# Decayed-score products of gated linear attention, divided in four parts between wide products

## The chip, the cores and the metric

The kernel runs on the 8 cores of one Trainium2 chip, one program on all of them. Every core computes 128 of the 1024 output rows and talks to no other core. The metric is the device time of the slowest core in microseconds (us), median of several executions. The profile shows the slowest core of one execution, here core 1.

## The reference

A decoder block over 1024 tokens of width 1024, in float32. Cut to what matters here:

```python
h = rmsnorm(x, norm1_g)
aq, ak, av, gq, gk, gv, gr, glr, ga, gb = split(h @ w_in)
attn_out = dilated_attention_mixer(aq, ak, av)               # 3 groups of 4 heads
log_a = log_sigmoid(glr @ w_gate_lr + b_gate) / 16           # 4 heads x 128 keys
o_gla = gla_chunked(gq, gk, gv, log_a)                       # gated linear attention
gla_out = rmsnorm(o_gla, gla_norm_g) * silu(gr)
mix = sigmoid(ga) * (attn_out @ w_branch_a) + sigmoid(gb) * (gla_out @ w_branch_b)
x = x + mix @ w_out
x = x + (silu(g) * u) @ w_ffn_down ; return rmsnorm(x)       # g, u = rmsnorm(x) @ w_ffn_in
```

The kernel computes the linear attention of its own 128 query tokens as scores. A score of query i and key j of a head is q_i . k_j, with every key channel multiplied by exp of the sum of `log_a` from j to i. The scores of all heads (`at_hi`, `at_lo`) then multiply x, and that result multiplies the weights of gv.

## The kernel before

**Work and order.** Each engine has its instructions written out by hand in one order, and semaphores tie them together. All weights come as 512 KB units in the order of a plan (`PLAN`). For each unit SyncE issues the load (`raw`), ScalarE rounds it to `whi` (`round_until`, L1033), VectorE forms the rest `wlo` (`split_until`, L1390), and TensorE multiplies three times in a reduced float32 format. `round_until(n)` and `split_until(n)` go on up to unit n, and `ahead(name)` goes three units past the last unit of a name. A unit has one of six early slots until the last gate unit; a load waits until the unit that was in its slot is multiplied.

**The stretch that is changed.** For the heads 0 to 3 the keys of the linear attention are multiplied (`gk0` to `gk3`, one unit each, eight steps k of six products with 512 columns, L629). Then come eight gate units of 128 tokens (`gr0`, `gr1`, `ga0`, `ga1`, four units of six products each, L583 to L585), and then the product of the scores with x (`scores_times_x`, L911) and with the values' weights (`times_values`, L924). Between them stand:

- `gate_logits(h)` (L786), two products that give the logits of head h's decay in banks 0 and 1. `gr0` writes bank 0 and therefore waits for `z_read` to reach 4, that is until ScalarE has read the logits of head 3.
- `decayed_scores(h)` (L829 to L842), sixteen small float32 products with 16 to 128 columns into banks 6 and 7. Its last one raises `at_done`. It waits for `gla_scaled` and `levels_scaled` (the keys and queries with their decays, from VectorE and GpSimd) and for `at_ready` and `own_kept` of the head before, which free the two banks.

**What hangs on `at_done` of a head h.** ScalarE: `round_scores(h)` (`at_hi`, L1226 and L1230) and the decays of the next heads (`decays_of_keys`, L1210 to L1212, and `decays_of_queries`, L1218 and L1219). VectorE: `keep_causal(h)` (L1637), `split_scores(h)` (`at_lo`, L1643 and L1648, which raises `at_ready` twice) and the scaling by the decays (`decay_keys`, L1606 to L1610, and `decay_queries`, L1617 to L1628). GpSimd: `level_keys` of the next head. ScalarE's order for the later heads is: `round_scores(1)`, `decays_of_keys(2)`, `decays_of_queries(2)`, one unit, `soft_gate(3)`. `soft_gate(h)` is L1191 and L1195, which read the logits (the second raises `z_read`), and L1197 and L1199, which raise `soft_ready`. VectorE's `log_decays(h)` (L1577 to L1596) needs `soft_ready`. `scores_times_x(0)` waits for `at_ready` to reach 8, all scores of all heads. So do the loads into the late slots.

**The attention's end.** `turn_attention` (L640) transposes the attention's result into bank 3. ScalarE rounds it (L1255), VectorE splits it (L1665, `attn_split`), and `gk2`, which writes banks 2 and 3, waits for that.

Of the kernel before, what the change touches and what calls it, by code (L numbers as in the profile page):

```python
# [30 lines left out]
P = 128  # L31
# [3 lines left out]
HALF = 512  # L35
STEP = 4
SUB = S // STEP
# [129 lines left out]
def block_program(nc):  # L167
# [25 lines left out]
    with ExitStack() as ctx:  # L193
# [376 lines left out]
        def _(pe):  # L570
# [246 lines left out]
            def decayed_scores(h):  # L817

                m = h % 2
                pe.wait_ge(gla_scaled, h + 1)
                pe.wait_ge(levels_scaled, h + 1)
                if h >= 1:

                    pe.wait_ge(at_ready, 2 * h - 1)
                    pe.wait_ge(own_kept, h)
                for t in range(4):
                    pe.matmul(ps[:, 6, t * P:(t + 1) * P], k_end[m][:, t * P:(t + 1) * P], q_l0[:, :],  # L829
                              start=True, stop=True)  # L830
                for t in range(4):
                    pe.matmul(ps[:, 7, t * P + 32 * t:t * P + 32 * t + 32], k_mid[m][:, t * P:(t + 1) * P],
                              q_mid[:, 32 * t:32 * t + 32], start=True, stop=True)
                    q = 32 * t + OWN_CH
                    pe.matmul(ps[0:CH, 7, t * P + q:t * P + q + OWN_CH],
                              k_end[m][:, HALF + t * P:HALF + t * P + CH], q_beg[:, q:q + OWN_CH],
                              start=True, stop=True)
                for blk in range(2):
                    at = 2 * blk * P + 64 * blk + 32
                    pe.matmul(ps[:, 7, at:at + 32], k_l2[:, blk, :], q_l2[:, blk, :], start=True, stop=True)  # L840
                for t in range(2):
                    mm = pe.matmul(ps[:, 7, t * P + 64:(t + 1) * P], k_l1[:, t * P:(t + 1) * P], q_l1[:, :],  # L842
                                   start=True, stop=True)
                mm.then_inc(at_done, 1)
# [33 lines left out]
            gla_keys(1, {1: logits_after_keys, 5: turn_attention})  # L878
            decayed_scores(0)
# [3 lines left out]
            decayed_scores(1)  # L883

            pe.wait_ge(gk_read, 2)
            gla_keys(3, {1: lambda: gate_logits(3)})
            decayed_scores(2)
            pe.wait_ge(z_read, HEADS)
            own("gr0", 0)
            own("gr1", 1)  # L890

            pe.wait_ge(gk_read, 3)
            own("ga0", 2)
            decayed_scores(3)
            own("ga1", 3)


# [1017 lines left out]
```

## Time and profile before

| | |
|---|---|
| median of 3 runs | 478.6 us (477.7 to 479.04) |
| the profiled execution: time | 476.5 us |
| its span, core 1 (the slowest) | 474.5 us |
| spans of the eight cores | 465.2 to 474.5 us |
| TensorE busy | 440.4 us, 93% of the span |
| VectorE busy | 336.7 us, 71% |
| ScalarE busy | 310.4 us, 65% |
| mean granted TensorE clock, core 1 | 0.972 |

Busy times are those of the profiled core. The clock is the share of full speed (2.4 GHz) that TensorE was granted, so 0.5 is 1.2 GHz. TensorE is the engine that does most; what matters is where it waits or runs at the lower clock.

### The profile page before, as it was taken

What the parts mean: (1) busy time and instruction counts of PE and PEld (TensorE: products, weight loads), DVE (VectorE), ACT (ScalarE), POOL (GpSimd) and SP (SyncE); (2) the same over time, 40 slices, a digit from 0 to 9 for tenths busy, and PEclk for the clock granted to TensorE, in tenths of its full rate; (3) what the DMA queues carried; (4) which work ended last, traced back from release to release, by engine and by line L of the source; (5) the groups of instructions that cost most, each with busy time, mean ns of one, the idle gap of its engine ahead of it and who ended that gap; (6) DMA issues with size and microseconds to landing.
All of it is one profiled execution on the core that took longest, in us unless ns stands there. A gap on an engine that the chain in (4) does not pass through costs nothing.

```text
span 474.5 us, 5789 instructions; the slowest of 8 cores (465.2 to 474.5 us)
## 1 busy us (share of the span) xinstructions
PE 440.4 (93%) x2216; PEld 369.9 (78%) x2216; DVE 336.7 (71%) x424; ACT 310.4 (65%) x429; POOL 55.3 (12%) x80
## 2 busy tenths in 40 slices
PE   2969999799999999999995998999999899999994
PEld 2948997689977779888873887888867678888882
DVE  2558668970169285677679765755599999989874
ACT  4564768868721946647947754745667788778773
POOL 1100003504600004141232200000000000000000
PEclk9979999999999999988988899999999999999998
DMA  7999939847511211011055679997899999999961
GB/s 211 284 335 334 318 138 320 287 158 241 183 51 50 80 54 50 13 62 46 3 142 221 222 229 303 340 349 278 260 294 316 334 295 337 342 339 311 325 267 44
DMA packets 29403, 103.99 MB, mean 219 GB/s; under 512 B 3616, under 2 KB 3744, under 8 KB 29376
## 3 DMA queue, kind: packets, MB, share of 16 engines
q1 hardware_dynamic: 27504, 97.66, 62.9%
q10 hardware_dynamic: 1152, 4.19, 2.7%
q0 software_dynamic: 720, 1.77, 1.2%
q8 instruction: 17, 0.28, 0.3%
q14 instruction: 10, 0.08, 0.1%
HBM read 103.09 MB, written 0.52 MB: 218 GB/s over the span
## 4 chain that ended last, share of the span: by engine, by line
PE 65%; DVE 22%; DMA 8%; ACT 3%; SPq 2%; issue 1%; DVEq 0%; ACTq 0%
PE ps L629 18%; DVE wlo L1390 11%; PE ps L583 7%; PE ps L585 6%; PE ps L584 6%; PE ps L911 6%; DMA raw<-wstream 4%; DMA x_sub<-xtok 4%; PE ps L924 2%; PE ps L608 2%; PE ps L607 2%; PE ps L606 2%; PE ps L1000 2%; PE ps L640 2%; PE ps L1002 2%; PE ps L1001 2%
## 5 line engine op out<-in xcount | busy, mean ns | idle before, releaser
L1390 DVE TENSOR_TENSOR wlo<-raw,whi 128x1024 fp32r<-128x1024 f32 x170 | 205.7, 1254 | 46.4 <-ACT whi L1033 45.8
L1033 ACT ACTIVATE whi<-raw 128x1024 fp32r<-128x1024 f32 x170 | 170.1, 1054 | 32.7 <-DMA raw<-wstream 31.9
L583 PE MATMUL ps<-wlo,h_hi 128*128 128x512 f32 x168 | 69.9, 416 | 13.5 <-DVE wlo L1390 13.5
L584 PE MATMUL ps<-whi,h_hi 128*128 128x512 f32 x168 | 68.0, 405 | 0.0
L585 PE MATMUL ps<-whi,h_lo 128*128 128x512 f32 x168 | 67.9, 404 | 0.0
L583 PEld LDWEIGHTS ps<-wlo,h_hi 128*128 128x128 f32 x168 | 33.2, 198 | 23.7 <-DVE wlo L1390 16.7
L585 PEld LDWEIGHTS ps<-whi,h_lo 128*128 128x128 f32 x168 | 33.0, 197 | 7.4
L584 PEld LDWEIGHTS ps<-whi,h_hi 128*128 128x128 f32 x168 | 33.3, 198 | 6.4
L629 PE MATMUL ps<-ht_lo,whi 128*128 128x512 f32 (+3 forms) x128 | 37.4, 374 | 0.0
L629 PE MATMUL ps<-ht_hi,whi 128*128 128x512 f32 (+3 forms) x128 | 36.0, 363 | 0.0
L629 PE MATMUL ps<-ht_hi,wlo 128*128 128x512 f32 (+3 forms) x128 | 36.0, 363 | 0.0
L466 POOL TENSOR_TENSOR ht_lo<-xt_raw,ht_hi 128x1024 fp32r<-128x1024 f32 x8 | 20.8, 2598 | 81.1 <-ACT ht_hi L1071 81.1
L629 PEld LDWEIGHTS ps<-ht_hi,whi 128*128 128x128 f32 x128 | 23.4, 193 | 3.6
L629 PEld LDWEIGHTS ps<-ht_hi,wlo 128*128 128x128 f32 x128 | 23.4, 193 | 3.5
L629 PEld LDWEIGHTS ps<-ht_lo,whi 128*128 128x128 f32 x128 | 23.3, 197 | 2.9
L911 PE MATMUL ps<-at_hi,wlo 128*128 128x512 f32 (+1 forms) x64 | 22.8, 356 | 0.0
L911 PE MATMUL ps<-at_hi,whi 128*128 128x512 f32 (+1 forms) x64 | 22.8, 355 | 0.0
L911 PE MATMUL ps<-at_lo,whi 128*128 128x512 f32 (+1 forms) x64 | 22.4, 350 | 0.0
L1000 PE MATMUL ps<-wlo,hid_hi 128*128 128x512 f32 x44 | 18.2, 413 | 0.7 <-DVE hid_lo L1780 0.7
L1298 ACT ACTIVATE ah_hi<-ps,vecs 128x512 fp32r<-128x512 f32 x8 | 5.5, 685 | 20.3 <-PE ps L911 20.3
L1002 PE MATMUL ps<-whi,hid_lo 128*128 128x512 f32 x44 | 17.2, 392 | 0.0
L1001 PE MATMUL ps<-whi,hid_hi 128*128 128x512 f32 x44 | 17.2, 391 | 0.0
(267 smaller groups left out, 831.3 us busy)
## 6 DMA issues: line engine op xcount, KB each, us to landing
raw<-wstream SPq DMA_DIRECT2D x162, 512.0 KB, 7.3
xt_raw<-xt SPq DMA_DIRECT2D x8, 512.0 KB, 9.8
x_all<-xtok ACTq DMA_DIRECT2D x8, 512.0 KB, 4.9
raw<-xblk SPq DMA_DIRECT2D x8, 512.0 KB, 9.2
x_raw<-x3t SPq DMA_DIRECT2D x4, 256.0 KB, 8.0
x_sub<-xtok SPq DMA_DIRECT2D x2, 512.0 KB, 16.3
x<-xtok SPq DMA_DIRECT2D x1, 512.0 KB, 12.4
gain_sb<-gain SPq DMA_DIRECT2D x1, 512.0 KB, 13.9
```

Of the source, the lines that this page charges most:

```text
L466: pool.tensor_tensor(ht_lo[:, c, :], xt_raw[:, c, :], ht_hi[:, c, :].bitcast(F32), ALU.subtract)\
L583: pe.matmul(dst, x_hi[:, k, :], w_lo[:, kk, :], start=first, stop=False)
L584: pe.matmul(dst, x_hi[:, k, :], w_hi[:, kk, :], start=False, stop=False)
L585: mm = pe.matmul(dst, x_lo[:, k, :], w_hi[:, kk, :], start=False, stop=last)
L606: pe.matmul(bank(b), x_hi(k, t), w_lo[:, kk, :], start=(k == 0), stop=False)
L629: mm = pe.matmul(flat[:, at:at + m], a[:, kk, cols], x(k, at - h * width, m), start=at // HALF not in opened, stop=(k == KC - 1 and a is w ...
L911: mm = pe.matmul(dst[:, :, q:P], a[:, t, :], s[:, t, :, q:P], start=(t == 0 and s is at_lo), stop=(t == KC - 1 and a is x_lo), skip_group_ ...
L1000: pe.matmul(bank(4 + half), x_hi, w_lo[:, kk, :], start=first, stop=False)
L1001: pe.matmul(bank(4 + half), x_hi, w_hi[:, kk, :], start=False, stop=False)
L1002: mm = pe.matmul(bank(4 + half), x_lo, w_hi[:, kk, :], start=False, stop=last)
L1033: act.activation(whi[SLOT[u]][:, :], raw[SLOT[u]][:, :], ACT.Copy).then_inc(rounded, 1)
L1390: dve.tensor_tensor(wlo[s][:, :], raw[s][:, :], whi[s][:, :].bitcast(F32), ALU.subtract)\
```

## The change

The function `decayed_scores(h)` becomes `decayed_part(h, part)`: part 0 is the four products with 128 columns and holds all the waits, parts 1 and 2 are four products each with 32 and 16 columns, part 3 is the last four and raises `at_done`. The parts of head 0 now stand after steps 3 to 6 of `gk1`, those of head 1 after steps 2 to 5 of `gk3` (no longer between `gk2` and `gk3`), those of head 2 after the four units of `gr1` (no longer before `gr0`), and those of head 3 after the four units of `ga1` (no longer before `ga1`). `turn_attention` moves from step 5 to step 7 of `gk1`, and `gate_logits(3)` from step 1 to step 0 of `gk3`. ScalarE and VectorE take `decays_of_keys(3)` and `decay_keys(3)` ahead of the scores of head 2. The number of instructions is the same on each engine.

```diff
-            gla_keys(1, {1: logits_after_keys, 5: turn_attention})
-            decayed_scores(0)
+            gla_keys(1, {1: logits_after_keys, 7: turn_attention, **decayed(0, 3)})
 
             pe.wait_ge(attn_split, 1)
             gla_keys(2, {1: lambda: gate_logits(2)})
-            decayed_scores(1)
 
             pe.wait_ge(gk_read, 2)
-            gla_keys(3, {1: lambda: gate_logits(3)})
-            decayed_scores(2)
+            gla_keys(3, {0: lambda: gate_logits(3), **decayed(1, 2)})
             pe.wait_ge(z_read, HEADS)
             own("gr0", 0)
-            own("gr1", 1)
+            for j in range(4):
+                token_unit("gr1", j, bank(1), h3_hi[:, :, P:SUB], h3_lo[:, :, P:SUB])
+                decayed_part(2, j)
 
             pe.wait_ge(gk_read, 3)
             own("ga0", 2)
-            decayed_scores(3)
-            own("ga1", 3)
+            for j in range(4):
+                token_unit("ga1", j, bank(3), h3_hi[:, :, P:SUB], h3_lo[:, :, P:SUB])
+                decayed_part(3, j)
...
             soft_gate(3)
-            round_until(FIRST["gr1"] + 1)
-            round_scores(2)
             round_until(LAST["gr1"])
             decays_of_keys(3)
+            round_scores(2)
             decays_of_queries(3)
             round_until(FIRST["ga0"])
...
             split_until(FIRST["gk2"] + GLA_AHEAD)
+            log_decays(3)
+            split_until(LAST["gr1"])
+            decay_keys(3)
             keep_causal(2)
-            log_decays(3)
-            split_until(FIRST["gr1"] + 2)
             split_scores(2)
-            decay_keys(3)
             decay_queries(3)
             ahead("gr0")
             ahead("gr1")
```

The first place is TensorE from the end of `gk3` to the first unit of `gr0`, where `wlo_71` is that unit. Before:

```order
L829 MATMUL ps<-q_l_149,k_end_133 128x128 [waits at_ready,own_kept,levels_scaled,gla_scaled]
...
L832 MATMUL ps<-q_mid,k_mid_135 128x32
L835 MATMUL ps<-q_beg,k_end_133 64x16
L840 MATMUL ps<-q_l_151,k_l_146 128x32 x2
L842 MATMUL ps<-q_l_150,k_l_145 128x64 x2
L583 MATMUL ps<-wlo_71,h_hi 128x512 [waits split,z_read]
```

In the change, from part 3 of head 1 (whose `at_done` is the second) on:

```order
L841 MATMUL ps<-q_l_151,k_l_146 128x32 x2
L843 MATMUL ps<-q_l_150,k_l_145 128x64 x2
L629 MATMUL ps<-ht_lo,whi_94 128x512 x2
L629 MATMUL ps<-ht_hi,whi_94 128x512 x2
L629 MATMUL ps<-ht_hi,wlo_76 128x512 x2
...
L583 MATMUL ps<-wlo_71,h_hi 128x512 [waits split,z_read]
```

Before, all of `gk3` and the sixteen products of head 2 stood between the `at_done` of head 1 and the wait for `z_read`; now twelve products of two steps of `gk3` do.

The second place is ScalarE in the change, from `round_scores(1)` to the decays of head 3. The order up to `soft_gate(3)` is that of before, with five more in the line numbers; `whi_93` is the first unit of `gr1`.

```order
L1231 ACTIVATE at_hi<-ps,stats 128x128 [waits at_done]
...
L1215 ACTIVATE stats<-stats 128x32 [waits at_done,sums_ready,diffs_ready]
...
L1223 ACTIVATE q_mid<-log_a 128x128 [waits at_done]
L1224 ACTIVATE q_beg<-b_cum 128x128
L1038 ACTIVATE whi_92<-raw_56 128x1024 [waits loaded3]
L1196 ACTIVATE soft<-ps,vecs 128x1024 [waits k_decayed,z_done]
L1200 ACTIVATE log_a<-ps,vecs 128x1024 [waits q_decayed]
```

Nothing moved here, but the first of these rows waits for an `at_done` that TensorE now raises inside `gk3`.

The third place is VectorE in the change, between the units of `gr1` and the first unit of `ga0` (`wlo_73`, the last row):

```order
L1610 TENSOR_TENSOR k_end_134<-ps,k_end_134 128x1024 [waits k_decayed,multiplied]
L1611 TENSOR_TENSOR k_mid_136<-ps,k_mid_136 128x512
L1614 TENSOR_TENSOR k_end_134<-k_end_134,vecs 128x512 [waits dve_chain]
L1641 COPY_PREDICATED at_own<-gla_mask,ps 128x512 [waits at_rounded,at_done]
L1647 SCALAR_TENSOR_TENSOR at_lo<-ps,stats,at_hi 128x128 [waits at_rounded]
L1652 SCALAR_TENSOR_TENSOR at_lo<-at_own,stats,at_hi 128x128 [waits at_rounded]
...
L1621 SCALAR_TENSOR_TENSOR q_mid<-gq_t,q_mid 128x128 [waits dve_chain,q_decayed]
...
L1394 TENSOR_TENSOR wlo_73<-raw_55,whi_91 128x1024 [waits rounded]
```

Before, the same piece, where `wlo_72` is the last unit of `gr1`:

```order
L1643 SCALAR_TENSOR_TENSOR at_lo<-ps,stats,at_hi 128x128 [waits at_rounded]
L1648 SCALAR_TENSOR_TENSOR at_lo<-at_own,stats,at_hi 128x128 [waits at_rounded]
...
L1606 TENSOR_TENSOR k_end_134<-ps,k_end_134 128x1024 [waits k_decayed,multiplied]
...
L1617 SCALAR_TENSOR_TENSOR q_mid<-gq_t,q_mid 128x128 [waits dve_chain,q_decayed]
...
L1390 TENSOR_TENSOR wlo_72<-raw_54,whi_90 128x1024 [waits rounded]
L1390 TENSOR_TENSOR wlo_73<-raw_55,whi_91 128x1024 [waits rounded]
```

The last unit of `gr1` moved ahead of this work. The wait for the `at_done` of head 2, raised now after that last unit, stands ahead of the first unit of `ga0`.

## Rows read from the trace of the kernel before

**Rows 1.** TensorE in order of time: start, length, line, count, wait before it.

```profile
29.82 0.79 PE L583 MATMUL ps<-wlo,h_hi 128*128 128x512 f32 x1 [3.55 <-DVE wlo L1390]
...
222.98 1.20 PE L629 MATMUL ps<-ht_lo,whi 128*128 128x512 f32 x2
...
235.93 1.05 PE L829 MATMUL ps<-q_l,k_end 128*128 128x128 f32 x8
...
239.91 0.78 PE L583 MATMUL ps<-wlo,h_hi 128*128 128x512 f32 x1
...
258.06 0.79 PE L583 MATMUL ps<-wlo,h_hi 128*128 128x512 f32 x1 [5.66 <-DVE wlo L1390]
...
271.57 0.48 PE L583 MATMUL ps<-wlo,h_hi 128*128 128x512 f32 x1
...
277.14 0.39 PE L911 MATMUL ps<-at_lo,whi 128*128 128x512 f32 x1
...
288.53 0.36 PE L924 MATMUL ps<-wlo,ah_hi 128*128 128x256 f32 x1 [1.98 <-DVE ah_lo L1695]
```

**Rows 2.** Busy time by stretch: length, engines, granted clock, DMA share and GB/s.

```profile
206.00:210.30 4.30, 4.30 (x15) 3.41 (x14) 2.02 (x3) 3.82 (x9) 0.43 (x3) 0.64 0.01 2
...
223.00:227.30 4.30, 4.30 (x15) 3.41 (x15) 4.27 (x10) 2.09 (x8) 3.03 (x9) 0.63 0.00 0
...
239.90:243.00 3.10, 3.10 (x9) 2.48 (x9) 2.68 (x3) 2.76 (x9) 0.00 (x0) 0.50 0.00 0
...
258.00:263.30 5.30, 5.24 (x12) 4.13 (x13) 4.02 (x5) 2.28 (x3) 1.45 (x1) 0.50 0.23 52
...
267.60:271.60 4.00, 4.00 (x34) 3.69 (x33) 1.84 (x2) 3.32 (x4) 0.00 (x0) 1.00 0.86 314
...
29.80:35.20 5.40, 5.38 (x13) 4.26 (x14) 3.99 (x4) 3.17 (x3) 0.00 (x0) 0.52 1.00 332
```

**Rows 3.** ScalarE and VectorE in order of time, after the attention's transposes.

```profile
200.67 0.58 ACT L1255 ACTIVATE attn_hi<-ps 128x512 fp32r<-128x512 f32 x1
...
204.99 0.68 DVE L1665 TENSOR_TENSOR attn_lo<-ps,attn_hi 128x512 fp32r<-128x512 f32 x1
```

**Rows 4.** ScalarE in order of time, decays of head 2 and gate of head 3.

```profile
227.54 0.21 ACT L1210 ACTIVATE stats<-stats 128x32 f32<-128x32 f32 x1
...
229.77 1.05 ACT L1033 ACTIVATE whi<-raw 128x1024 fp32r<-128x1024 f32 x1
230.72 1.09 ACT L1191 ACTIVATE soft<-ps,vecs 128x1024 f32<-128x1024 f32 x1
231.71 1.10 ACT L1195 ACTIVATE log_a<-ps,vecs 128x1024 f32<-128x1024 f32 x1
...
235.07 1.15 ACT L1199 ACTIVATE soft<-soft,stats 128x1024 f32<-128x1024 f32 x1
```

**Rows 5.** VectorE in order of time, decays of head 3 and the units around them.

```profile
240.82 1.21 DVE L1577 SCALAR_TENSOR_TENSOR log_a<-log_a,soft 128x1024 f32<-128x1024 f32 x1
...
246.44 2.35 DVE L1390 TENSOR_TENSOR wlo<-raw,whi 128x1024 fp32r<-128x1024 f32 x2
...
250.60 1.12 DVE L1643 SCALAR_TENSOR_TENSOR at_lo<-ps,stats,at_hi 128x128 fp32r<-128x128 f32 x4
...
255.21 0.51 DVE L1617 SCALAR_TENSOR_TENSOR q_mid<-gq_t,q_mid 128x128 f32<-128x128 f32 x1
...
256.79 4.62 DVE L1390 TENSOR_TENSOR wlo<-raw,whi 128x1024 fp32r<-128x1024 f32 x4
```

**Rows 6.** ScalarE and VectorE in order of time, scores of head 3.

```profile
271.80 1.14 ACT L1226 ACTIVATE at_hi<-ps,stats 128x128 fp32r<-128x128 f32 x4 [0.85 <-PE ps L842]
272.90 1.28 ACT L1230 ACTIVATE at_hi<-at_own,stats 128x128 fp32r<-128x128 f32 x4
...
274.22 1.14 DVE L1648 SCALAR_TENSOR_TENSOR at_lo<-at_own,stats,at_hi 128x128 fp32r<-128x128 f32 x4
275.28 2.35 DVE L1390 TENSOR_TENSOR wlo<-raw,whi 128x1024 fp32r<-128x1024 f32 x2
```

More of the change, by code:

```diff
@@ L815, in all_lo, with decayed_part @@
                 return ht_lo[:, k, first:first + width]
-            def decayed_scores(h):
+            def decayed_part(h, part):
                 m = h % 2
[L822 to L844, printed above, removed]
@@ new lines, in decayed_part @@
+                if part == 0:
+                    pe.wait_ge(gla_scaled, h + 1)
+                    pe.wait_ge(levels_scaled, h + 1)
+                    if h >= 1:
+                        pe.wait_ge(at_ready, 2 * h - 1)
+                        pe.wait_ge(own_kept, h)
+                    for t in range(4):
+                        pe.matmul(ps[:, 6, t * P:(t + 1) * P], k_end[m][:, t * P:(t + 1) * P], q_l0[:, :],
+                                  start=True, stop=True)
+                elif part < 3:
+                    for t in (2 * part - 2, 2 * part - 1):
+                        pe.matmul(ps[:, 7, t * P + 32 * t:t * P + 32 * t + 32], k_mid[m][:, t * P:(t + 1) * P],
+                                  q_mid[:, 32 * t:32 * t + 32], start=True, stop=True)
+                        q = 32 * t + OWN_CH
+                        pe.matmul(ps[0:CH, 7, t * P + q:t * P + q + OWN_CH],
+                                  k_end[m][:, HALF + t * P:HALF + t * P + CH], q_beg[:, q:q + OWN_CH],
+                                  start=True, stop=True)
+                else:
+                    for blk in range(2):
+                        at = 2 * blk * P + 64 * blk + 32
+                        pe.matmul(ps[:, 7, at:at + 32], k_l2[:, blk, :], q_l2[:, blk, :], start=True, stop=True)
+                    for t in range(2):
+                        mm = pe.matmul(ps[:, 7, t * P + 64:(t + 1) * P], k_l1[:, t * P:(t + 1) * P], q_l1[:, :],
+                                       start=True, stop=True)
+                    mm.then_inc(at_done, 1)
@@ L846, in turn_near_probs, with decayed @@
+            def decayed(h, first_k):
+                return {first_k + part: lambda part=part: decayed_part(h, part) for part in range(4)}
             def turn_near_probs():
```

## The prediction

> **What bounds the kernel now.** I read the page first: TensorE does most of the work, so I looked for where it waits or runs at 1.2 GHz. Then I read TensorE in order of time from the keys of the linear attention to the scores' product with x [rows 1]. It is nearly gapless there. One long wait stands out, 5.66 us ahead of the last unit of gr1, and a short one of 1.98 us ahead of the first product with the values' weights. The stretches by granted clock are the third view [rows 2]. After the decayed scores of heads 0, 1 and 2 the wide products run at the lower clock for about 3 us each time: 4.30 us at 0.64, 4.30 us at 0.63, 3.10 us at 0.50. Length times (1 - clock) is the time lost: 1.55, 1.6 and 1.55 us, together 4.7 us. After the 5.66 us wait it is 5.30 us at 0.50; twelve products ran there, at full clock they take 2.8 us, so 2.5 us are lost. The scores of head 3 ran at 1.00 and no slow stretch came behind them. So in this stretch some 13 us are not work: waits of 5.7 and 2.0 us, and 7.2 us of clock less what a wait would cover.
>
> The other engines I read in order of time as well [rows 3 to 6], for how long the chain is that starts at each at_done. Those chains lie beside TensorE's work today. The 5.66 us wait shows how little it takes: VectorE works 6.2 us (250.60 to 256.79) on scores and decays before it turns to the next units [rows 5].
>
> **The sum, as a timetable of core 1.** No work is added or removed. What changes is what TensorE still has to do while each chain runs. Unit prices: a unit of a gate takes 5.57/4 = 1.39 us at full clock (271.57 to 277.14); gk3 takes 12.95 us (222.98 to 235.93), less 1.6 us of clock 11.35 us, thus 0.45 for the two logits' products and 1.36 for each of eight steps; a head's decayed scores take 3.98 us (235.93 to 239.91) [rows 1, 2]. I take another 0.3 us per head for changing between narrow and wide products four times, an estimate from the first wide product behind a head's scores, which takes 0.48 where its fellows take 0.39 [rows 1].
>
> Step 1, head 0 in gk1. The same products stand between the start of gk1 and the start of gk2, so TensorE reaches gk2 at 206.0 as before. But the attention's transposes are now the last of them, and gk2 needs attn_split: rounding 0.58 and split 0.68 [rows 3], with about 0.15 of signals 1.4 us. Before, steps 6 and 7 and the scores lay over this. gk2 starts at 207.4. GpSimd too waits for these transposes ahead of its sums for head 1, so the decays of head 1 come some 4 us later; their user, the scores of head 1, moves back by more than a whole gk2, so this costs nothing unless it grows past that cover.
>
> Step 2, the clock in gk2 and gk3. No narrow products stand right ahead of either. I take both at full clock: gk2 11.4, to 218.8. In gk3 the last part of head 1 comes behind six steps: 6 x 1.36 + 0.45 + 3.98 + 0.3 = 12.9, so at_done of head 1 is at 231.7 and gk3 ends 2.7 later at 234.4. Gain so far: scores of head 2 aside, before stood at 235.9, so 1.5 us.
>
> Step 3, a new wait ahead of gr0. gr0 writes bank 0 and waits until ScalarE has read the logits of head 3. ScalarE is in order, and ahead of that read stands round_scores(1), which now waits until 231.7. Then come 0.2 + 2.3 (both halves of the rounding, 271.80 to 272.90 and 1.28 less overlap [rows 6]), decays of head 2 2.23 (227.54 to 229.77), a unit 0.95, and the two reads 0.99 and 1.0 [rows 4]: 7.65 us. z_read comes at 239.4; TensorE has 2.7 us of work for it and waits 4.9 us. gr0 starts at 239.4, where before it started at 239.91, but with the scores of head 2 still to do.
>
> Step 4, a wait ahead of gr1. soft_ready follows z_read by 3.5 us (232.7 to the end of L1199 at 236.2 [rows 4]), 242.9; log_decays(3) takes 5.6 (240.82 to 246.44) and the split of gr1's first unit 1.2 [rows 5]: 249.7. gr0 takes 5.6 at full clock; after 4.9 us of waiting I add the 2.5 us of the slow start, to 247.5. So gr1 starts at 249.8 after 2.3 us. The slow start is hidden here.
>
> Step 5, gr1 with head 2: 5.6 + 3.98 + 0.3 = 9.9, to 259.7. The 5.66 us wait inside gr1 is gone, as its last unit is split early.
>
> Step 6, the wait comes back ahead of ga0. VectorE splits that unit only behind the scores of head 2 and the queries of head 3, and these begin at at_done, 259.7. From a head's end to its last at_lo are 3.7 us (271.6 to 275.28 [rows 6]), then decay_queries 1.6 (255.21 to 256.79) and the split 1.2 [rows 5]: 6.6 us with a signal. Cover: none, nothing stands between. ga0 starts at 266.3 and slowly, as after the 5.66: 5.6 + 2.5, to 274.4.
>
> Step 7, ga1 with head 3: 9.9, to 284.3. Its loads wait for units multiplied four to six units earlier, and these land in time at this pace.
>
> Step 8, a wait ahead of the product with x. It needs at_ready of all heads. Before, ga1 (5.57 us) lay over the 3.7 us; now nothing does. 284.3 + 3.8 = 288.1, against 277.14: 11.0 us late. Last, the 1.98 us wait at 288.53: it was for a unit whose load starts when ga1 ends; that load now runs during the new wait, so 2.0 us come back. And after 3.8 us without work the two products with x (9.4 us) start slowly, +2.5. First product with the values' weights: 288.1 + 9.4 + 2.5 = 300.0, against 288.53, 11.5 us late. The late loads wait for the same at_ready and start 11 us late with it, so behind this point everything is shifted alike.
>
> The profiled execution took 476.5 us; it comes to 488.0. The median of the runs is 2.1 above that execution, so I say 490 us.
>
> **The clock at x, weighed.** A wait of 1.98 us left the next stretch fast (0.36 for the first product of 256 columns); one of 3.55 us was followed by 5.40 us at 0.52, one of 5.66 us by 5.30 us at 0.50 [rows 1, 2]. The 3.8 us of step 8 are next to 3.55, so I take the slow start; without it the sum is 9.0. The Trainium skill, TensorE: Matmul & The Clock Gate, section "HAM oscillation — how this bites in real kernels", says that an engine which idles for its input between bursts starts every burst at the lower clock. By that rule a change meant to keep wide products around narrow ones loses where it opens waits, and step 8 costs 2.5; the trace agrees at both of its long waits. By the rows of the short wait alone it would cost nothing.
>
> **The rivals.**
> (a) Forecast: the chains at at_done show at four places, +11.5, 490. The range of its own terms is 486 to 494.
> (b) The clock decides: one mechanism, the slow stretches behind heads 0 to 2. If the waits of steps 3, 6 and 8 were covered, for instance because ScalarE read the logits before at_done of head 1, 4.7 us and more would come back: 476.5 - 4.7 = 471.8, median about 474. For it speaks that 4.7 us are really lost [rows 2]. Against it: 2.7 us of products cover 7.65 us, and at steps 6 and 8 nothing covers 6.6 and 3.8. It decides only if the new waits together stay under 4.7 plus the 5.66 that goes, 10.4; I count 1.4 + 4.9 + 2.3 + 6.6 + 3.8 = 19.0.
> (c) The waits overlap more than I say: no slow starts at ga0 and x (-5.0), hand-over of step 1 hidden (-1.4). Then +5.1, 484.
> (d) More clock is lost: a slow start behind the 2.3 us wait at gr1 or amid narrow parts (+2.5) and the sums on GpSimd reach past their cover (+1). On a core that had no 1.98 us wait nothing comes back (+2.0). Then 493 to 496.
> (e) The change doesn't do what it says: parts between wide products leave the clock at 1.2 GHz for whole stages. gk3 alone would then take 5 us more: 495 or above.
>
> **How the numbers follow.** (a) 0.66, (b) 0.04, (c) 0.13, (d) 0.12, (e) 0.05. From no change a measurement here can tell about 0.3%, 1.4 us. Faster is (b), 0.04; within 0.3% 0.03, where (c) grows further; slower 0.93. The range 484 to 495 leaves out (b), half of (e) and the edges of (c) and (d).
>
> **What would show it.** In the changed kernel's trace: gk2 and gk3 at clock 1.00 and a wait of about 1.4 us ahead of gk2 (steps 1, 2); about 5 us ahead of gr0, released by ScalarE's L1200 (3); 2 us ahead of gr1 by VectorE's split (4); no long wait inside gr1 (5); 6.6 us ahead of ga0 by VectorE's split (6); 3.8 us ahead of the first product with x, and no wait ahead of the first with the values' weights (8); slow stretches behind steps 3, 6 and 8. I am wrong if ScalarE reads the logits of head 3 before the end of gk3, or if the waits merge into fewer.

## The result, and the profile after

The changed kernel takes 490.83 us (median of 4 runs, 490.19 to 492.21), the kernel before 478.15 us (4 runs, 475.81 to 479.04). The ratio is 1.0269, with a 95% interval of 1.0237 to 1.0301: slower, as forecast, and 0.8 us from the number. The profiled execution took 491.34 us; its slowest core is core 4, span 489.4 us, mean granted clock 0.965.

Start with the slices of the page. In the changed kernel TensorE's row has a trough in slices 20 to 24 of the 40 (232 to 294 us), the slices of the gates' units and of the product with x, and the granted clock falls with it:

```profile
span 489.4 us, 5789 instructions; the slowest of 8 cores (482.7 to 489.4 us)
PE 441.0 (90%) x2216; PEld 369.3 (75%) x2216; DVE 335.6 (69%) x424; ACT 310.3 (63%) x429; POOL 53.7 (11%) x80
...
PE   2959999799999999899675969999999999999994
...
PEclk9979999999999999999788979999999999999998
```

The instructions are the same 2216. So ask which waits fill the trough. TensorE's waits, grouped by who ended them (total, how often, longest):

```profile
PE ps L583 <- DVE wlo L1394: 16.6, 8, 5.9
...
PE ps L916 <- issue: 4.7, 1, 4.7
PE ps L583 <- ACT log_a L1200: 4.7, 1, 4.7
PE ps L629 <- DVE attn_lo L1669: 1.4, 1, 1.4
```

The last three have no counterpart before; the first holds two of the waits below, 2.56 and 5.86. In order of time on core 4, whose gk1 starts at 190.04 where core 1 of before started at 189.99, so that the times of [rows 1] and of these rows can be laid side by side:

```profile
207.58 0.73 PE L629 MATMUL ps<-ht_lo,whi 128*128 128x512 f32 x2 [1.41 <-DVE attn_lo L1669]
...
231.21 0.64 PE L843 MATMUL ps<-q_l,k_l 128*128 128x64 f32 x4
...
239.41 0.79 PE L583 MATMUL ps<-wlo,h_hi 128*128 128x512 f32 x1 [4.74 <-ACT log_a L1200]
...
249.77 0.50 PE L583 MATMUL ps<-wlo,h_hi 128*128 128x512 f32 x1 [2.56 <-DVE wlo L1394]
...
251.72 1.91 PE L828 MATMUL ps<-q_l,k_end 128*128 128x128 f32 x8
...
260.50 0.64 PE L843 MATMUL ps<-q_l,k_l 128*128 128x64 f32 x4
...
267.00 0.76 PE L583 MATMUL ps<-wlo,h_hi 128*128 128x512 f32 x1 [5.86 <-DVE wlo L1394]
...
284.29 0.64 PE L843 MATMUL ps<-q_l,k_l 128*128 128x64 f32 x4
...
289.66 0.77 PE L916 MATMUL ps<-at_lo,whi 128*128 128x512 f32 x1 [4.74 <-issue]
...
301.52 0.33 PE L929 MATMUL ps<-wlo,ah_hi 128*128 128x256 f32 x1
```

Five waits, 19.3 us together, ahead of gk2, gr0, gr1, ga0 and the product with x. All eight cores have the same five: 1.41, 4.74, 1.9 to 3.3, 5.86, 4.74; three of them (cores 2, 3 and 5) have one of 1.0 us more inside ga0. The 5.66 us inside gr1 and the 1.98 us ahead of the values' product are gone. The first of these was there before on every core (5.7 to 6.6 us on six; on cores 6 and 7 it is 2.0 us ahead of gr1 and 4.3 inside it), the second on core 1 alone. The first product with the values' weights comes 13.0 us later than before (301.52 against 288.53).

The stretches by granted clock (length, PE, PEld, DVE, ACT, POOL, clock, DMA share, GB/s), to be laid beside [rows 2]:

```profile
239.40:243.90 4.50, 4.49 (x11) 3.52 (x12) 2.83 (x6) 4.45 (x4) 0.18 (x1) 0.50 0.11 35
250.80:253.90 3.10, 3.10 (x13) 2.74 (x12) 2.32 (x3) 0.07 (x1) 2.71 (x5) 0.50 0.47 153
267.00:271.00 4.00, 4.00 (x10) 3.09 (x11) 2.85 (x3) 4.00 (x6) 1.32 (x1) 0.50 0.06 9
289.70:295.00 5.30, 5.30 (x13) 4.14 (x14) 5.30 (x5) 3.81 (x5) 0.00 (x0) 0.50 1.00 294
```

Two of the three slow stretches of [rows 2] behind the decayed scores are gone: gk2 and gk3 run at full clock. The third, at the start of gr0, is still there (4.50 us, 3.10 before), now behind a wait. The one behind the 5.66 us wait has moved with that wait to ga0, and two are new, in gr1 and in the product with x. So each of the four stands at or right behind a wait.

Executions in which the cores of a die were slowed are left out of every comparison, and so are cores 6 and 7 of the profile of the fourth experiment, which leaves one to three executions of some experiments.

The experiments ran on three chips, on which the kernel before took 474.83 us (one execution; the first four experiments), 476.9 us (median of 11; the transposes, the splits ahead on either kernel, the four edits at once) and 476.6 us (median of 8; the rest). "Less than the changed kernel" below sets a median from there against the 490.83 us above, and so holds up to 3.3 us of difference between chips. The traces give a second measure that is free of what comes ahead of the changed stretch: the time from the first product of gk1 to the core's end, mean of the eight cores of the profiled execution. It is 282.6 us before (280.8 to 284.5 by core) and 297.1 us in the changed kernel (295.5 to 299.4).

### The profile page after: what moved, and what is told of

Same layout as the page of the kernel before. It is cut to its first block, busy times and chain, and to the rows that moved or that the text cites. A ratio compares the mean times of both kernels' runs of the same rounds, so it can differ in the third digit from the quotient of the medians.

```text
span 489.4 us, 5789 instructions; the slowest of 8 cores (482.7 to 489.4 us)
## 1 busy us (share of the span) xinstructions
PE 441.0 (90%) x2216; PEld 369.3 (75%) x2216; DVE 335.6 (69%) x424; ACT 310.3 (63%) x429; POOL 53.7 (11%) x80
## 4 chain that ended last, share of the span: by engine, by line
PE 61%; DVE 17%; DMA 9%; ACT 8%; SPq 2%; issue 1%; ACTq 0%; DVEq 0%
PE ps L629 16%; DMA raw<-wstream 9%; DVE wlo L1394 9%; PE ps L916 8%; PE ps L583 6%; PE ps L584 5%; PE ps L585 5%; ACT whi L1038 2%; PE ps L929 2%; PE ps L608 2%; PE ps L606 2%; PE ps L607 2%; PE ps L640 2%; PE ps L1005 1%; PE ps L1007 1%
## 5 line engine op out<-in xcount | busy, mean ns | idle before, releaser
L466 POOL TENSOR_TENSOR ht_lo<-xt_raw,ht_hi 128x1024 fp32r<-128x1024 f32 x8 | 19.6, 2452 | 80.8 <-ACT ht_hi L1076 80.8
L916 PE MATMUL ps<-at_lo,whi 128*128 128x512 f32 (+1 forms) x64 | 23.6, 368 | 4.7 <-issue 4.7
L629 PEld LDWEIGHTS ps<-ht_lo,whi 128*128 128x128 f32 x128 | 21.7, 189 | 5.6 <-issue 1.7
L1699 DVE SCALAR_TENSOR_TENSOR ah_lo<-ps,vecs,ah_hi 128x512 fp32r<-128x512 f32 x8 | 6.0, 751 | 22.3 <-ACT ah_hi L1302 22.3
L916 PEld LDWEIGHTS ps<-at_lo,whi 128*128 128x128 f32 x64 | 12.7, 199 | 6.8 <-issue 4.8
```

What stands on the lines that cost most here:

```text
L466: pool.tensor_tensor(ht_lo[:, c, :], xt_raw[:, c, :], ht_hi[:, c, :].bitcast(F32), ALU.subtract)\
L629: mm = pe.matmul(flat[:, at:at + m], a[:, kk, cols], x(k, at - h * width, m), start=at // HALF not in opened, stop=(k == KC - 1 and a is w ...
L916: mm = pe.matmul(dst[:, :, q:P], a[:, t, :], s[:, t, :, q:P], start=(t == 0 and s is at_lo), stop=(t == KC - 1 and a is x_lo), skip_group_ ...
```

## The experiments

The first five undo or change one part of the change each.

**Head 3's products whole, ahead of ga1.**

```diff
-            for j in range(4):
-                token_unit("ga1", j, bank(3), h3_hi[:, :, P:SUB], h3_lo[:, :, P:SUB])
-                decayed_part(3, j)
+            decayed_scores(3)
+            own("ga1", 3)
```

> The changed kernel with head 3's sixteen products in one block between ga0 and ga1 again, nothing else. Theory (what costs is that a chain of other engines' work behind at_done is no longer covered): ga1's 5.6 us again lie over the scores' rounding and splitting and the split of the first unit of x. The 4.74 us wait ahead of the first product with x goes, with its slow start of 2.65 us; the wait of about 2 us for the unit loaded at ga1's end comes back ahead of the first product with the values' weights. Sum -5.2 us, 485.6. Rival (narrow products between wide ones cost by themselves, waits are a by-product): one of four heads is undone, a quarter of 12.7 us, 3 us or less, 487.7 or more. Rival (the clock): no change of waits, only slow stretches move, within 1 us.

Measured: 483.6, 482.89, 483.89 us, 7.2 less than the changed kernel; from gk1 to the end 290.2 us, 6.9 less. The last product of ga1 and the first with x now touch (core 3, TensorE in order of time):

```profile
284.97 0.39 PE L585 MATMUL ps<-whi,h_lo 128*128 128x512 f32 x1
285.20 0.39 PE L919 MATMUL ps<-at_lo,whi 128*128 128x512 f32 x1
```

The 4.74 us wait and its slow start (5.30 us at 0.50, 2.65 us lost) add to 7.4 us. One edit, one wait, one price: this is about half of the whole loss (12.7 by the medians, 14.6 by the traces). The other four waits stayed as they were. The 2 us wait that I expected back ahead of the values' product came only on core 5, with 1.00 us, which is why 7 us are won and not 5.2.

**Head 2's products whole, ahead of gr1.**

```diff
-            for j in range(4):
-                token_unit("gr1", j, bank(1), h3_hi[:, :, P:SUB], h3_lo[:, :, P:SUB])
-                decayed_part(2, j)
+            decayed_scores(2)
+            own("gr1", 1)
```

> The changed kernel with head 2's products in one block between gr0 and gr1, nothing else. Theory: they fill the 2.56 us wait ahead of gr1 and at_done of head 2 comes some 10 us earlier, but VectorE and ScalarE hold the decays of head 3 ahead of that head's scores, and those wait for GpSimd's sums. The wait ahead of ga0 stays at 6 us or so, but ga0 starts near 263.2 instead of 267.0, and the slow stretch inside gr1 (1.55 us) goes. -3.8 us, 487.0. If only the position of at_done against ga0 mattered, the wait of 5.86 us would vanish: -8, 483. Rival (interleaving costs by itself): -3, 487.8, with the wait ahead of ga0 unchanged in size and gr1 quicker.

Measured: 486.59 and 485.43 us, 4.8 less; from gk1 to the end 293.8 us, 3.3 less. The time alone can't decide between the theory and the rival of the expectation, which forecast 3.8 and 3; the waits can. The wait ahead of gr1 is gone, as four microseconds of narrow products lie over it. The wait ahead of ga0 is neither gone nor the same: 5.0 us on core 1 and 7.0 on core 5, 4.5 to 7.5 on the others, though ga0 as a whole comes 3.3 us earlier (core 5, gr0's start to ga0's start 24.1 us, 27.4 in the changed kernel): its first unit still stands in VectorE's queue behind scores and decays.

**ScalarE reads the logits of head 3 ahead of rounding head 1's scores**, and VectorE likewise. TensorE's order is untouched.

```diff
-            round_scores(1)
+            round_until(FIRST["gk2"] + GLA_AHEAD)
             decays_of_keys(2)
             decays_of_queries(2)
-            round_until(FIRST["gk2"] + GLA_AHEAD)
             soft_gate(3)
+            round_scores(1)
```

> The changed kernel with ScalarE reading head 3's logits ahead of rounding head 1's scores (and VectorE taking the log decays of head 3 ahead of splitting head 1's scores); TensorE's order untouched. Theory: the wait ahead of gr0 falls from 4.74 to under 1 us, and gr1 starts when the log decays of head 3 and the split of its first unit are done, near 245.2 instead of 249.8, then all later waits stay. -5 us, 485.8. Rival (interleaving itself costs): TensorE's order is the same, so no change, 490.8.

Measured: 486.98, 486.91, 486.56, 486.21 us, 4.2 less; from gk1 to the end 293.1 us, 4.0 less. The wait ahead of gr0 is gone, so it was ScalarE's order that made it, not the pace of TensorE. On every core gr0 now starts 44.7 us behind gk1, where it took 49.4. The slow start of gr0 is gone too, but that buys nothing: from gr0 to gr1 it is 10.36 us in both kernels, as VectorE's split is the last there, and the wait ahead of gr1 is longer by what gr0 became shorter (core 6):

```profile
246.46 0.80 PE L583 MATMUL ps<-wlo,h_hi 128*128 128x512 f32 x1 [4.63 <-DVE wlo L1394]
```

**Each head's sixteen products in one block where its last part stood** (of head 3 the first three parts one unit ahead of the last), the block kernel from here on. Spreading is undone; the times at which at_done rises are kept. The lines for heads 1 and 2:

```diff
-            gla_keys(3, {0: lambda: gate_logits(3), **decayed(1, 2)})
+            gla_keys(3, {0: lambda: gate_logits(3), 5: lambda: decayed_scores(1)})
...
-            for j in range(4):
-                token_unit("gr1", j, bank(1), h3_hi[:, :, P:SUB], h3_lo[:, :, P:SUB])
-                decayed_part(2, j)
+            own("gr1", 1)
+            decayed_scores(2)
```

> Each head's products in blocks where the changed kernel has its last part: head 0 whole behind step 6 of gk1, head 1 whole behind step 5 of gk3, head 2 whole behind gr1, head 3's parts 0 to 2 behind the third unit of ga1 and part 3 behind the fourth. at_done of every head comes when it did, but the products are not spread. Theory (waits): same waits at the same four places, 490.8 within 1.5 us, whatever is spread or not; slow wide products behind head 1 are hidden in the wait ahead of gr0. Rival (spreading costs by itself): most of the loss goes, below 484. Rival (spreading keeps the clock up and is worth its 4.7 us): slower than the changed kernel by 2 to 4 us, 493 to 495.

Measured: 490.5 us, in one execution. In the profile cores 0, 1, 2, 4 and 5 have the waits of the changed kernel, 1.41, 4.74, about 2.5, 5.86 and 4.74. Core 3 has 3.16 us ahead of gr0: the wide products behind head 1's block ran at 0.66 there, and the wait was shorter by what that cost. On all these cores but core 2, gk1 to the end takes 296.6 to 297.4 us, as in the changed kernel. So the loss is in when each head ends, and not in the mixing of narrow and wide products. Core 2 shows the other side: the clock fell behind head 0's block, ahead of a chain and not ahead of a wait, and from gk1 to gr0 it took 50.5 us instead of 49.4. There spreading is worth 1.1 us. The trace of core 0 shows one more thing, the clock inside gr1. Here only wide products stand in gr1:

```profile
249.72 0.50 PE L583 MATMUL ps<-wlo,h_hi 128*128 128x512 f32 x1 [2.62 <-DVE wlo L1398]
250.06 0.40 PE L584 MATMUL ps<-whi,h_hi 128*128 128x512 f32 x1
250.30 0.49 PE L585 MATMUL ps<-whi,h_lo 128*128 128x512 f32 x1
250.59 0.63 PE L583 MATMUL ps<-wlo,h_hi 128*128 128x512 f32 x1
```

The unit starts at full clock (0.40 for a product) and falls to 0.63 within 1 us. So the fall comes without narrow products too; what it follows here is the wait.

**The attention's transposes behind step 5 of gk1 again.**

```diff
-            gla_keys(1, {1: logits_after_keys, 7: turn_attention, **decayed(0, 3)})
+            def turn_between():
+                decayed_part(0, 2)
+                turn_attention()
+            gla_keys(1, {1: logits_after_keys, **decayed(0, 3), 5: turn_between})
```

> The changed kernel with the attention's transposes behind step 5 of gk1 again (behind part 2 of head 0), nothing else. Theory (waits): the 1.41 us wait ahead of gk2 goes and all behind it comes 1.4 us earlier: -1.4, 489.4 against 490.8. Rival (an engine later in the chain absorbs it, since ScalarE's wait of 7 us ahead of head 1's scores is there anyway): no change.

Measured: 490.7, 488.44, 489.72 us (ratio to the kernel before 1.0255, 1.0195 to 1.0315). The 1.41 us wait is gone from the trace; the median is 1.1 less, which these executions can't tell from the 1.4 of the wait nor surely from nothing. The trace can: from gk1 to gr0 it takes 47.6 us on all eight cores, where the changed kernel takes 49.4. So the rival, that a later engine absorbs it, fell. From gk1 to the end it is 294.7 us, 2.4 less, as on four cores the clock did not fall behind the wait ahead of gr1 (1.8 to 2.2 us there).

**Three units of ga0 rounded and split ahead of head 2's scores.** The remedy for the 5.86 us wait.

```diff
-            round_until(LAST["gr1"])
+            round_until(FIRST["ga0"])
             decays_of_keys(3)
+            round_until(FIRST["ga0"] + 2)
             round_scores(2)
...
-            split_until(LAST["gr1"])
+            split_until(FIRST["ga0"])
             decay_keys(3)
+            split_until(FIRST["ga0"] + 2)
             keep_causal(2)
```

> The changed kernel with the first three units of ga0 rounded and split ahead of the work on head 2's scores (ScalarE and VectorE only; TensorE's order untouched). Theory (waits): the 5.86 us wait ahead of ga0 becomes one of about 2 us ahead of its fourth unit, and the slow start of 2 us goes or shrinks: -6 to -7, 484. The 4.74 us wait ahead of x stays. Rival (the units are not loaded in time, their slots come free too late): the wait moves by less than 2 us, 489 or more. Rival (interleaving itself): no change.

Measured: 489.12, 488.92, 490.23, 492.23 us (1.0266, 1.021 to 1.0322), 1.1 less; from gk1 to the end 295.5 us, 1.7 less. I had expected 6 to 7, a miss. The wait ahead of ga0 is gone and stands ahead of its fourth unit instead, 5.0 us, and 6.68 on cores 3, 6 and 7. What is late there is read on core 7, ScalarE, then VectorE, then TensorE:

```profile
265.35 1.28 ACT L1283 ACT_TABLE_LOAD   x1
266.65 1.27 ACT L1283 ACTIVATE silu_r<-ps,stats 128x512 f32<-128x512 f32 x2
267.80 3.89 ACT L1038 ACTIVATE whi<-raw 128x1024 fp32r<-128x1024 f32 x4
```

```profile
268.89 3.73 DVE L1395 TENSOR_TENSOR wlo<-raw,whi 128x1024 fp32r<-128x1024 f32 x2 [1.96 <-ACT whi L1038]
```

```profile
271.54 0.79 PE L583 MATMUL ps<-wlo,h_hi 128*128 128x512 f32 x1 [6.68 <-DVE wlo L1395]
```

ScalarE loads a table and works the two activations of the output gate, 2.5 us, before it rounds the fourth unit. On core 4 of the changed kernel the table load lay beside the split of the first unit and TensorE waited for nothing inside ga0; with three units ahead it is the last.

**Four edits at once** (head 3 whole, logits first, transposes behind step 5, splits ahead, as above).

> All four edits on the changed kernel: head 3 in one block ahead of ga1, logits of head 3 read first, transposes behind step 5, three units of ga0 split ahead. Theory: the single results add, 7.2 + 4.3 + 1.4 + 6.5 = 19.4 us off 490.8: 471.4, and faster than the kernel before by 1 to 1.5%. Rival (behind x the loads set the pace, so an earlier x gives nothing back past the old time): 478.

Measured: 480.27 and 480.31 us, 10.5 less than the changed kernel, where the four gains taken one by one would give 7.2 + 4.2 + 1.1 + 1.1 = 13.6, and I had expected 19.4. By the traces it is 285.1 us from gk1 to the end, 12.0 less. Up to gr0 the gains add: gr0 comes 6.4 us earlier than in the changed kernel, 4.7 from the logits and 1.7 from the transposes. Where the rest of the sum went is open. Two waits remain on all cores, 4.6 ahead of gr1 and 5.0 ahead of ga0's fourth unit.

**The same with ga0's fourth unit rounded ahead of the table load.**

```diff
             decays_of_queries(3)
-            round_until(FIRST["ga0"])
+            round_until(LAST["ga0"])
```

> The kernel of the four edits with one more on ScalarE: all units of ga0 are rounded ahead of the table load and the two silu of the gates gr. In its trace the 5.0 us wait ahead of ga0's fourth unit ends with that unit's rounding, 2.5 us behind the silu. Theory: that wait falls to about 1.5 to 2.5 us and its slow start goes with it: -3 to -5 us, 475.5 to 477.5 against 480.3. Rival (that unit's load is what comes late): -1 or less.

Measured: 472.21, 471.89, 471.15 us; ratio to the kernel before 0.9904, interval 0.9875 to 0.9932, so 1% faster; from gk1 to the end 278.9 us, 3.7 less than before. This kernel beats both. Its waits on core 6, the slowest:

```profile
242.19 0.50 PE L583 MATMUL ps<-wlo,h_hi 128*128 128x512 f32 x1 [4.62 <-DVE wlo L1402]
...
259.32 0.50 PE L583 MATMUL ps<-wlo,h_hi 128*128 128x512 f32 x1 [1.60 <-DVE wlo L1402]
...
271.48 0.47 PE L923 MATMUL ps<-at_lo,whi 128*128 128x512 f32 x1 [1.01 <-issue]
```

and the clock behind each of the three:

```profile
242.20:246.20 4.00, 4.00 (x15) 3.52 (x16) 4.00 (x10) 4.00 (x6) 1.05 (x5) 0.57 0.15 33
259.30:263.30 4.00, 3.98 (x27) 3.51 (x27) 2.26 (x1) 3.98 (x6) 2.37 (x1) 1.00 0.83 290
271.50:276.80 5.30, 5.30 (x27) 4.59 (x28) 4.32 (x4) 3.37 (x4) 0.00 (x0) 1.00 1.02 281
```

Core 6 alone has a fourth wait, 1.73 us ahead of the values' product at 282.74, released by VectorE's `ah_lo`; the 5.0 us behind it ran at 0.66, which is part of why this core is the slowest. The edit is 8.4 us less than the four together, for one ScalarE instruction moved. From ga0 to ga1 it is 11.4 us instead of 16.9: the wait shrank from 5.0 to 1.6, 3.4 us, and the slow start behind it is gone, 2.1 us. From gk1 to the end the mean is 6.2 us less. The remaining 2 us of the 8.4 are not in the stretch that the edit touches: ahead of gk1, where the two programs are the same, the core that ends last is 3.1 us earlier in the second profile (gk1 from 188.89 us, core 6, against 191.99, core 7). So by the traces the edit is worth some 6 us, and not 8.4.

**The splits ahead, on the kernel before.** If the 5.66 us wait is the order of VectorE's work, it should go there too.

```diff
             round_scores(2)
-            round_until(LAST["gr1"])
+            round_until(FIRST["ga0"] + 1)
             decays_of_keys(3)
+            round_until(FIRST["ga0"] + 2)
             decays_of_queries(3)
...
-            split_until(FIRST["gr1"] + 2)
+            split_until(LAST["gr1"])
             split_scores(2)
+            split_until(FIRST["ga0"] + 1)
             decay_keys(3)
+            split_until(FIRST["ga0"] + 2)
             decay_queries(3)
```

> The kernel before the change with the last unit of gr1 and three units of ga0 rounded and split ahead of, or between, the work on head 2's scores and head 3's decays. TensorE's order is that of before. Theory: its 5.66 us wait inside gr1 becomes a wait of about 2 us ahead of ga0 and one of 3 us ahead of its fourth unit; -1 to -4 us against the kernel before. It shows how much of e7's gain has nothing to do with the spreading.

Measured: 477.93 to 479.95 us in six executions, ratio 1.0034 (1.0006 to 1.0063). Not faster; if anything 0.3% slower, and from gk1 to the end 284.5 us, 1.9 more than before. The one wait became three.

**The same with ga0's fourth unit rounded early**, as in the best kernel.

> The kernel before the change with units split ahead, as in the run that gave 1.0034, and the units of ga0 rounded ahead of the silu as well. Theory: the 3.47 us wait ahead of ga0's fourth unit was ScalarE's table load and two silu; it goes with its slow start, -3 to -4 against that run, ratio to before 0.994 to 0.998. Rival (any order only moves the wait): 1.00 to 1.004.

Measured: 476.3 to 480.68 us in ten executions, ratio 1.0038 (1.0008 to 1.0068). The theory missed again. TensorE on core 7:

```profile
256.08 0.47 PE L583 MATMUL ps<-wlo,h_hi 128*128 128x512 f32 x1 [1.29 <-DVE wlo L1391]
...
260.59 0.50 PE L583 MATMUL ps<-wlo,h_hi 128*128 128x512 f32 x1 [1.52 <-DVE wlo L1391]
...
265.73 0.80 PE L583 MATMUL ps<-wlo,h_hi 128*128 128x512 f32 x1 [3.48 <-DVE wlo L1391]
```

ScalarE had begun to round the fourth unit at 258.17, so it is not the late one. VectorE is, and its row shows something odd. Beside it GpSimd, same core:

```profile
261.82 2.72 DVE L1629 TENSOR_TENSOR q_l<-q_beg,vecs 128x32 f32<-128x32 f32 x2
264.47 4.62 DVE L1391 TENSOR_TENSOR wlo<-raw,whi 128x1024 fp32r<-128x1024 f32 x4
```

```profile
262.14 2.35 POOL L564 TENSOR_TENSOR silu_r<-silu_r,gla_gain 128x1024 f32<-128x1024 f32 x1
```

Two products of 128x32 take 2.72 us where they take 0.28 when GpSimd is idle (core 3 of the kernel before with the splits ahead, at 263.44); the second is held until GpSimd's multiply of the output gate ends. On the other cores too an instruction of VectorE that meets L564 is held, mostly this one; on core 0 it is one of the four splits, which take 6.80 us together instead of 4.62. It was so with the splits ahead alone too (core 7, 2.71 us from 257.62). With gr1's last unit done early both activations of the gate follow each other on ScalarE, and GpSimd's multiply, which waits for them, falls into the middle of decay_queries(3). That the 3.48 us wait would be some 2.2 us shorter without it (6.80 less 4.62 on core 0) is an estimate from these rows and was not tried.

**Head 0 alone spread in gk1, on the kernel before**, transposes behind step 5.

```diff
-            gla_keys(1, {1: logits_after_keys, 5: turn_attention})
-            decayed_scores(0)
+            gla_keys(1, {1: logits_after_keys, 3: lambda: decayed_scores(0, (0,)), 4: lambda: decayed_scores(0, (1,)),
+                         5: turn_between, 6: lambda: decayed_scores(0, (3,))})
```

> The kernel before the change with head 0 alone spread, behind steps 3 to 6 of gk1, the transposes still behind step 5. The one part of the change that moves no at_done past its cover. Theory (waits cost, the clock pays): no new wait ahead of gk2, and the 1.55 us of lower clock at gk2's start go on the cores that had them; less 0.4 us for switching. 0 to -1.2 us on the slowest core, ratio 0.997 to 1.000. Rival (spreading costs by itself): 3 us slower, a quarter of the change's loss.

Measured: 475.1, 476.98, 478.77 us, ratio 1.0002 (0.9932 to 1.0071). This is the part of the change that does what it seems to promise: the slow stretch at the start of gk2 is gone (gk1's start to head 1's products 27.28 us on core 1, 28.95 before). Whether anything comes of it the three times can't tell, as their interval is 0.7% or 3.3 us to either side. In the traces, one of each kernel, it is kept: the wait inside gr1 is 5.88 us where it was 5.66, and from gk1 to gr0 core 1 takes 48.2 us instead of 49.9. But only cores 1, 5 and 7 of the kernel before took 49.9; four others had 48.2 there already. From gk1 to the end the mean is 281.4 us, 1.2 less.

**Both on the kernel before**: head 0 spread, splits ahead, fourth unit rounded early.

> Both edits on the kernel before: head 0 spread in gk1 and the units of ga0 rounded and split ahead. Theory: they add, ratio 0.991 to 0.997 to the kernel before. Rival (what comes early at gr0 waits for its units later on): no better than either alone.

Measured: 477.19 to 481.0 us in eight executions, ratio 1.0056 (1.0016 to 1.0096). A miss, with the same 3.48 us wait ahead of ga0's fourth unit on seven of the eight cores. From gk1 to the end it is 283.7 us, 1.2 more than before: the two edits add to about what they did alone (1.2 less and 2.1 more). The rounding moved ahead wins some 6 us on top of the late heads and nothing on the early ones. Not tried on the kernel before is the order of the logits, so whether the best kernel needs the late heads is open.

## Why the prediction was right, and where it was not

The forecast was rival (a), the chains at at_done that show because nothing is left to cover them; it held, and (b), (c) and (e) fell. Of (d) one term came, the slow start behind the wait ahead of gr1 (step 5). The edits above are its test: cover the chain of head 3 again and 7.2 us come back, let ScalarE read the logits first and 4.2 do, and put the products in blocks at the late places and, on five of the six cores compared, nothing changes. The last, with gk2 and gk3 at 1.00, excludes (e) and the part of (d) about narrow parts. By its own steps:

Steps 1 and 2. Wait ahead of gk2 1.41 (said 1.4), gk2 from 207.58 (207.4), both stages at full clock, at_done of head 1 at 231.21 + 0.64 = 231.85 (231.7). These gave back 3.1 of the 4.7 us of clock that rival (b) counts. They are in the sum: without them at_done of head 1, and with it everything up to gr0, would come later by as much. The third stretch, at the start of gr0, is hidden in the wait of step 4 and cost nothing.

Step 3. Wait 4.74 (4.9), gr0 from 239.41 (239.4). The chain of ScalarE, link by link, is the one that was added up from [rows 4] and [rows 6]; its first and last rows are now

```profile
231.89 1.14 ACT L1231 ACTIVATE at_hi<-ps,stats 128x128 fp32r<-128x128 f32 x4 [7.48 <-PE ps L843]
...
238.24 1.12 ACT L1200 ACTIVATE log_a<-ps,vecs 128x1024 f32<-128x1024 f32 x1
```

Step 4. Wait 2.56 (2.3), gr1 from 249.77 (249.8). The slow start of gr0, 4.50 us at 0.50, is hidden in it, as said.

Step 5 is wrong by 1.5 us: gr1 with head 2 took 260.50 + 0.64 - 249.77 = 11.4 us, not 9.9. After the 2.56 us wait the clock fell 1 us into gr1, 3.10 us at 0.50, 1.55 us lost. I had priced a slow start behind the waits of 4.9, 6.6 and 3.8 us and put one behind 2.3 under rival (d), with 0.12. My reason was the row of the 1.98 us wait, which is fast; 2.3 lies far nearer to it than to 3.55. Other cores of the kernel before would have warned: core 6 waits 2.04 us ahead of gr1, core 7 waits 2.02, and the four microseconds behind (core 6) are

```profile
245.70:249.70 4.00, 4.00 (x11) 3.19 (x12) 4.00 (x10) 2.48 (x5) 2.75 (x5) 0.57 0.66 221
```

One core's row was taken for all. That the slow start is the whole miss of this step is seen on core 6 of the changed kernel: it waited 1.92 us ahead of gr1, its clock stayed at 1.00, and gr1 with head 2 took 9.8 us, as forecast.

Step 6. Wait 5.86 (6.6), ga0 from 267.00 (266.3). The size of one term was off: decay_queries, priced at 1.6 from [rows 5], took 1.07, as its instructions ran at 0.2 to 0.3 us each with GpSimd idle:

```profile
264.56 0.28 DVE L1621 SCALAR_TENSOR_TENSOR q_mid<-gq_t,q_mid 128x128 f32<-128x128 f32 x1
...
265.63 1.22 DVE L1394 TENSOR_TENSOR wlo<-raw,whi 128x1024 fp32r<-128x1024 f32 x1
```

In [rows 5] the same first row is 0.51; GpSimd was scaling keys beside it (254.58 to 256.38). The slow start came, 4.00 us at 0.50 and a little more.

Step 7. ga1 ends at 284.29 + 0.64 = 284.9 (284.3).

Step 8. The wait ahead of x was 4.74, not 3.8. The step "It needs at_ready of all heads" was short of one thing that its own row showed: the last row of [rows 6] is the split of the next unit, and that unit is x's. Now

```profile
287.29 1.14 DVE L1652 SCALAR_TENSOR_TENSOR at_lo<-at_own,stats,at_hi 128x128 fp32r<-128x128 f32 x4
288.35 3.49 DVE L1394 TENSOR_TENSOR wlo<-raw,whi 128x1024 fp32r<-128x1024 f32 x3
```

and TensorE starts at 289.66, when the first of these splits is done; the 1.1 us of it stand behind the scores. The slow start came (2.65 us, said 2.5), the 1.98 us wait went. The rule of the Trainium skill, TensorE: Matmul & The Clock Gate, section "HAM oscillation — how this bites in real kernels", by which an engine that idles for its input starts every burst at the lower clock, was on the right side on this core: behind the waits of 4.74, 5.86 and 4.74 us the first microsecond ran at 0.50. It is not so behind every long wait: on core 0 the first microsecond behind the 4.74 us ahead of gr0 ran at 0.78 and the next three at 0.51.

The sum to the values' product: 13.0 us, said 11.5. Up to gr1 the timetable was met within 0.2 us; the 1.5 between them are +1.4 (end of gr1, step 5), -0.7 (step 6) and +0.9 (step 8's wait), less 0.1. The last sentence of the step, that the late loads wait for the same at_ready, is false. Only the two loads furthest on do; the others wait for ga1's last unit alone and ran during the wait. It had no consequence.

Behind that point "everything is shifted alike" holds on seven cores: from the first values' product to the end of the span they take 185.9 to 186.2 us, and core 1 before took 474.5 - 288.53 = 186.0. Core 4 took 187.9, and so makes the span of this execution: near its end ScalarE sat 1.61 us before a load and TensorE 0.79 behind it. The medians, 12.7 apart, do not show these 1.9 us.

That the number came within 0.8 us is in part luck. The errors of steps 5, 6 and 8 partly cancel. The term "2.0 us come back" of step 8 holds for core 1 of the kernel before alone; the other seven had no such wait, the case that rival (d) names. And core 1 was the slowest way through this stretch: from gk1 to the end the mean of all cores grew by 14.6 us, not by 11.5. The mechanism, step by step, is borne out more firmly than the number.

## What to carry to other kernels

Work that looks like filler between big products may be the cover of someone else's chain: before it is moved, write down for each signal that it raises how long the chain behind it is, and what TensorE still has to do then. A wait is removed only when every engine's queue ahead of the next user is short; each time the longest is cut, look for the next one, in ScalarE's order too. Clock lost to a short slow stretch costs nothing ahead of a wait that another engine sets (gr0 in the changed kernel, gk3 on core 3 of the block kernel), and its full price ahead of the signal that starts such a chain (gk1 on core 2 of the block kernel). Before a gain between two kernels is put down to an edit, look whether it lies in the stretch that the edit touches.

## What the runs showed of the hardware

The fall of the clock does not always come with the first product behind a wait. In the changed kernel's gr1 after 2.56 us, in the best kernel's gr1 after 4.62 us and in the block kernel's gr1 after 2.62 us the first unit's product is fast (0.77 to 0.97 in the first microsecond) and the next three microseconds run at 0.50 or 0.51. So the granted clock of the next four microseconds must be read, not the first row. The length of the wait alone does not tell what follows. Behind waits of 1.0 and 1.6 us it stayed at 1.00. It did so behind 1.92 (changed kernel, core 6), 1.98 (kernel before, core 1) and 2.05 to 2.17 us (cores 4, 6 and 7 with the transposes behind step 5), all ahead of gr1 but the second. It did not behind 1.73 (best kernel, core 6, ahead of the values' product) nor behind 2.02 and 2.04 (kernel before, cores 7 and 6).

VectorE and GpSimd hold each other up. Beside VectorE's splits, a GpSimd copy of seven columns takes 1.19 us, the length of a split, where it takes 0.20 alone (core 4 of the changed kernel):

```profile
208.22 0.20 POOL L521 COPY stats<-b_cum 128x7 f32<-128x7 f32 x1
...
249.71 1.19 POOL L521 COPY stats<-b_cum 128x7 f32<-128x7 f32 x1
```

So the sums of head 3 take 7 us where those of head 1 take 1.7, and the kernel before with the splits ahead and the fourth unit rounded early shows the reverse, VectorE held until GpSimd's multiply ends. The Trainium skill, SBUF — State Buffer, section "SBUF: two separate sides", says that the two share a pair of ports as an exclusive lock, held for a whole instruction. The trace agrees, 0.28 against 2.72 us on the one side and 0.20 against 1.19 on the other.
